# A decoder block on eight cores: GLA value weights applied to summed rows of x, own tokens projected with tokens stationary

## What was changed

The GLA values of earlier chunks are no longer projected. For each of the 7 earlier chunks, raw rows of x (tokens stationary) are multiplied by decayed keys (256 columns), and the seven products are summed in PSUM; the sum, times the norm's gain, is split and multiplied once by the value weights, which gives the state at entry. The decay of a token goes to the end of the past, by sums over later chunks. Keys of all tokens, and q, g and v of the own tokens, are projected with the tokens stationary and two tiles of weights (256 columns) moving. Weights pass through a ring with 3 places for high parts and 4 for low parts (the raw weights land where the low part is then written), in half-unit order; the order of the tiles changes.

```diff
--- before.py
+++ after.py
...
-STATE_TILES = [(n, f) for n in ("gla_lo", "gla_k", "gla_v", "lo", "k", "v") for f in range(IN_TILES[n][1])]
-OWN_TILES = [(n, f) for n in ("gla_q", "gla_g", "r", "g_lo") for f in range(IN_TILES[n][1])]
-OWN_BEHIND = ("gla_k1", "gla_k1", "gla_v0", "gla_v0", "gla_v1", "gla_v3", "v0", "v1", "v2", "v3", "v3")
-PLAN = [(name, f, whole) for state in STATE_TILES for (name, f), whole in
-        [(state, True)] + [(own, False) for own, behind in zip(OWN_TILES, OWN_BEHIND) if behind == f"{state[0]}{state[1]}"]]
+PLAN = [(name, f, name not in ("gla_q", "gla_g", "r", "g_lo")) for name, (_, n) in IN_TILES.items() for f in range(n)]
...
+UNITS = ([("gla_k", 0, 0), ("gla_k", 0, 1), ("lo", 0, None)]
+         + [(name, f, half) for name, f in (("gla_q", 0), ("gla_g", 0), ("gla_g", 2)) for half in range(2)]
+         + [("k", f, None) for f in range(RT)] + [("gla_v", f, half) for f in (0, 2) for half in range(2)]
+         + [(name, f, None) for f in range(RT) for name in ("v", "r")] + [("g_lo", 0, None)])
...
+HI_SLOTS, LO_SLOTS = 3, 4
...
-                        sp.wait_ge(w_split, 2 * (n - RAW + 1))
-                    sp.dma_start(w[:, n % RAW], w_in[n + 1].rearrange("p (k f) -> p k f", f=P)).then_inc(w_landed[n % RAW], 16)
+                    name, f, part_of = UNITS[n]
+                    slot, before_it = LO_PLACE[n]
+                    if before_it is not None:
+                        sp.wait_ge(multiplied, done_count(before_it))
...
+                def rows_times(out, c, kt, whi, wlo):
+                    hi, lo = (x[:, kt, c * P:(c + 1) * P] for x in (h_hi, h_lo))
+                    for m, (a, b) in enumerate(((hi, whi), (lo, whi), (hi, wlo))):
+                        ins = g_mm(out, a, b, start=(kt == 0 and m == 0), stop=(kt == KD - 1 and m == 2))
+                    return ins
+                def keys_of(c, woven=None):
+                    chunk_split(pe, c)
                     for kt in range(KD):
...
+                        if c == 0 and kt % 2 == 0:
+                            half_split(kt // HKT, kt % HKT // 2)
+                        ins = rows_times(key_b(c), c, kt, *moving_weights(kt // HKT, kt % HKT))
+                        if c == LAST and kt == HKT - 1:
+                            ins.then_inc(multiplied, 1)
+                        if c == LAST and kt == KD - 1:
+                            ins.then_inc(multiplied, 1)
+                        if woven is not None:
+                            woven(kt)
+                    if c % 2 and c < LAST:
+                        ins.then_inc(keys_done, 1)
+                def own_pair(name, f, out, states=None):
+                    for part_of in range(2):
+                        n = UNIT_AT[name, f, part_of]
+                        for kt in range(HKT):
+                            if kt % 2 == 0:
+                                half_split(n, kt // 2)
+                            whi, wlo = moving_weights(n, kt)
+                            at_kt = part_of * HKT + kt
+                            if states is not None:
+                                pe.wait_ge(outer_split, at_kt + 1)
+                                pair = slice(states * P, (states + 1) * P)
+                                for m, (a, b) in enumerate(((g_hi[:, at_kt, pair], whi), (g_lo[:, at_kt, pair], whi),
+                                                            (g_hi[:, at_kt, pair], wlo))):
+                                    g_mm(states_b[:, states, :], a, b, start=(at_kt == 0 and m == 0),
+                                         stop=(at_kt == KD - 1 and m == 2))
+                            ins = rows_times(out, LAST, at_kt, whi, wlo)
+                        ins.then_inc(multiplied, 1)
...
+                def own_cums():
+                    pe.wait_ge(logged, 2)
+                    for f in range(GF):
+                        ins = g_mm(own_cum_b[:, f, :], la[:, LAST, f * P:(f + 1) * P], k.const["cums"][:, 0:CUM],
+                                   start=True, stop=True)
+                    ins.then_inc(own_summed, 1)
+                def suffix(c):
+                    if c == PAST - 1:
+                        pe.wait_ge(after_made, 1)
+                    if c == 1:
+                        pe.wait_ge(raised, 3)
+                    ins = g_mm(suffix_b[:, c, :], after, la[:, c, :], start=True, stop=(c == PAST - 1))
+                    if c < PAST - 1:
+                        rest = la[:, PAST - 1, :] if c == PAST - 2 else later[:, c, :]
+                        if c < PAST - 2:
+                            pe.wait_ge(later_summed, PAST - 2 - c)
+                        ins = g_mm(suffix_b[:, c, :], k.const["ones"], rest, start=False, stop=True)
+                    if c in (0, 2):
+                        ins.then_inc(suffix_summed, 1)
...
+                def outer_product(c):
+                    if c == 0:
+                        pe.wait_ge(raised, 5)
+                        pe.wait_ge(keys_split, 2)
+                    pe.wait_ge(x_split, c + 1)
+                    for d in range(KD):
+                        for m, (a, b) in enumerate(((x_hi[:, c % 2, d, :], key_hi[:, c, :]), (x_lo[:, c, d, :], key_hi[:, c, :]),
+                                                    (x_hi[:, c % 2, d, :], key_lo[:, c, :]))):
+                            ins = g_mm(outer_b(d), a, b, start=(c == 0 and m == 0 and d % 2 == 0),
+                                       stop=(c == PAST - 1 and m == 2), skip_group_check=True)
+                    ins.then_inc(outer_done, 1)
...
+                def values(pair):
+                    if pair:
+                        pe.wait_ge(entered, pair)
+                        pe.wait_ge(v_kept, pair)
+                    own_pair("gla_v", 2 * pair, v_own_b[:, pair * 2 * GV:(pair + 1) * 2 * GV], states=pair)
...
+                    if place == end_of("lo", 0):
+                        pe.wait_ge(keys_kept, PAIRS)
+                        own_pair("gla_q", 0, q_b)
+                        own_cums()
+                        for c in (6, 5, 4, 3, 2):
+                            suffix(c)
+                        own_pair("gla_g", 0, gate_b[:, 0:2 * GV])
+                        suffix(1)
+                        suffix(0)
+                        own_pair("gla_g", 2, gate_b[:, 2 * GV:])
+                    elif place == amid("k", 0):
+                        turn_own()
+                    elif place == end_of("k", 0):
+                        outer_product(0)
+                    elif place == amid("k", 1):
+                        outer_product(1)
+                        outer_product(2)
+                    elif place == end_of("k", 1):
+                        outer_product(3)
+                    elif place == amid("k", 2):
+                        outer_product(4)
+                        outer_product(5)
+                    elif place == end_of("k", 2):
+                        outer_product(6)
+                    elif place == amid("k", 3):
+                        scores()
+                        values(0)
+                    elif place == end_of("k", 3):
+                        values(1)
...
+                def round_x(c):
+                    if c == 0:
+                        act.wait_ge(summed, 1)
+                    elif c == 1:
+                        act.wait_ge(strips_done, NC)
+                        chunk_split(act, NC - 1)
+                    else:
+                        act.wait_ge(outer_done, c - 1)
+                    copy(x_hi[:, c % 2, :, :], tok[:, c, :].rearrange("p (f t) -> p f t", t=P)).then_inc(x_rounded, 1)
...
+                def round_outer():
+                    act.wait_ge(outer_done, PAST)
+                    for d in range(KD):
+                        fn(g_hi[:, d, :], outer_b(d), ACT.Copy, scale=k.par["norm_mix_g"][:, d:d + 1]).then_inc(outer_rounded, 1)
+                def keep_v(pair):
+                    act.wait_ge(multiplied, done_count(UNIT_AT["gla_v", 2 * pair, 1]))
+                    cols = slice(pair * 2 * GV, (pair + 1) * 2 * GV)
+                    fn(v_own[:, cols], v_own_b[:, cols], ACT.Copy, scale=own_rstd).then_inc(v_kept, 1)
...
+                def sum_later():
+                    dve.wait_ge(logged, 2)
+                    for n, c in enumerate(range(PAST - 3, -1, -1)):
+                        former = la[:, PAST - 1, :] if n == 0 else later[:, c + 1, :]
+                        if n:
+                            dve.wait_ge(later_summed, n)
+                        tt(later[:, c, :], former, la[:, c + 1, :], ALU.add).then_inc(later_summed, 1)
+                def weigh_keys(some, n):
+                    dve.wait_ge(raised, n)
+                    for c in some:
+                        stt(out=keys_tok[:, c, :], in0=keys_tok[:, c, :], scalar=rstd_sq[:, c:c + 1], in1=decay[:, c, :],
+                            op0=ALU.mult, op1=ALU.mult).then_inc(weighted, 1)
+                def rest_keys(some, n):
```

(214 more changed lines are left out.)

528 lines of the change are left out of this document (246 added, 282 removed).

## The program it belongs to

```python
def gla_chunked(q, k, v, log_a):          # S_t = diag(a_t) S_{t-1} + k_t^T v_t, o_t = q_t S_t; chunked form
...
def hybrid_layer(x, mem, ...):
    h = rms_norm(x, norm_mix_g)           # x (1, 1024, 1024) float32
    z = h @ w_in                          # columns: GLA q 256, k 256, v 512, g 512, a_lo 16; RWKV r, k, v 512 each, lo 64+64, g_lo 128
    o_gla = gla_mixer(z[..., :N_GLA_COLS], gla_wa2, gla_ba, gla_norm_g)   # 4 heads, keys of 64, values of 128
    o_rwkv = rwkv7_mixer(z[..., N_GLA_COLS:], ...)                        # 8 heads of 64, token shift, recurrence
    x = x + jnp.concatenate([o_gla, o_rwkv], axis=-1) @ w_out
    x = x + memory_cross_attention(rms_norm(x, ...), rms_norm(mem, ...), wq_mem, wkv_mem, wo_mem)
    x = x + swiglu_ffn(rms_norm(x, norm_ffn_g), w_gate_up, w_down)
    return x                              # then a final rms_norm
```

## Baseline

| | us |
|---|---|
| time, median of 3 runs | 719.66 (714.73 to 723.89) |
| profiled execution, own time | 715.2 |
| its span on the slowest core (2) | 713.4 |
| TensorE busy / VectorE / ScalarE / GpSimd | 654.7 / 423.8 / 350.6 / 181.5 |

### Its profile

One profiled execution on the slowest core, in us unless ns is written; L12 is line 12 of the kernel. 1 busy time (PEld: TensorE's weight loads), 2 busy tenths in 40 slices (PEclk: granted clock), 3 DMA queues, 4 the chain that ended last, 5 costly groups with the idle time before them and its releaser, 6 DMA issues. The chain is left out here.

```text
span 713.4 us, 15078 instructions; the slowest of 8 cores (698.2 to 713.4 us)
## 1 busy us (share of the span) xinstructions
PE 654.7 (92%) x6494; PEld 550.4 (77%) x6494; DVE 423.8 (59%) x539; ACT 350.6 (49%) x498; POOL 181.5 (25%) x323
## 2 busy tenths in 40 slices
PE   5998999999999988879999999999998879999994
PEld 4997988877778776669788797788886656788883
DVE  4442130243376477775787878864446736698883
ACT  4525220222364346755656666433344524877772
POOL 1523431321123373633163362505000000000000
PEclk9999999999999999957999999999979999999998
DMA  8504121111002102700003002202118974599970
GB/s 259 171 30 134 51 68 59 60 34 56 29 30 68 60 5 68 244 12 9 11 10 128 12 11 64 77 10 67 69 53 269 327 288 172 189 324 336 346 283 30
DMA packets 33396, 80.68 MB, mean 113 GB/s; under 512 B 19713, under 2 KB 20914, under 8 KB 26546
## 3 DMA queue, kind: packets, MB, share of 16 engines
q1 hardware_dynamic: 33330, 79.72, 34.0%
HBM read 78.14 MB, written 1.57 MB: 112 GB/s over the span
## 5 line engine op out<-in xcount | busy, mean ns | idle before, releaser
L474 PE MATMUL banks<-proj_h_hi,proj_w_hi 128*128 128x512 f32 (+2 forms) x296 | 110.7, 374 | 0.9 <-DVE shared L852 0.9
L664 POOL TENSOR_TENSOR proj_w_lo<-proj_w,proj_w_hi 128x512 fp32r<-128x512 f32 x52 | 69.2, 1351 | 166.0 <-ACT proj_w_hi L534 165.8
L2553 DVE TENSOR_TENSOR tail_w_lo<-ring,tail_w_hi 128x2048 fp32r<-128x2048 f32 x43 | 97.8, 2290 | 19.9 <-ACT tail_w_hi L2471 19.7
L474 PE MATMUL banks<-proj_h_hi,proj_w_lo 128*128 128x512 f32 (+2 forms) x296 | 105.9, 358 | 0.0
L474 PE MATMUL banks<-proj_h_lo,proj_w_hi 128*128 128x512 f32 (+2 forms) x296 | 105.7, 357 | 0.0
L2471 ACT CAST tail_w_hi<-ring 128x2048 fp32r<-128x2048 f32 x43 | 82.1, 1918 | 23.3 <-PE banks L2351 16.9
L534 ACT CAST proj_w_hi<-proj_w 128x512 fp32r<-128x512 f32 x52 | 29.7, 620 | 107.0 <-PE banks L474 97.5
L1862 POOL TENSOR_TENSOR shared<-shared 64x14 f32<-64x14 f32 (+6 forms) x112 | 37.7, 336 | 122.0 <-DMA shared<-raw_blocks 114.0
L474 PEld LDWEIGHTS banks<-proj_h_hi,proj_w_hi 128*128 128x128 f32 x296 | 56.6, 191 | 9.5 <-DVE shared L852 1.1
L474 PEld LDWEIGHTS banks<-proj_h_hi,proj_w_lo 128*128 128x128 f32 x296 | 56.2, 190 | 8.7
L474 PEld LDWEIGHTS banks<-proj_h_lo,proj_w_hi 128*128 128x128 f32 x296 | 56.5, 191 | 7.6 <-issue 0.2
(11 more groups left out here) (408 smaller groups left out, 1557.0 us busy)
## 6 DMA issues: line engine op xcount, KB each, us to landing
ring<-in_units SPq DMA_DIRECT2D x53, 1024.0 KB, 11.7
proj_w<-in_w_in SPq DMA_DIRECT2D x26, 512.0 KB, 4.0
z_rwkv<-in_x SPq DMA_DIRECT2D x8, 512.0 KB, 9.9
mem_early_tok<-in_mem SPq DMA_DIRECT2D x2, 512.0 KB, 6.6
consts<-in_consts SPq DMA_DIRECT2D x1, 514.0 KB, 12.9
raw_blocks<-consts SPq DMA_DIRECT2D x8, 64.0 KB, 2.2
shared<-raw_blocks SPq DMA_DIRECT2D x8, 64.0 KB, 2.3
solved_blocks<-shared SPq DMA_DIRECT2D x8, 64.0 KB, 1.9
```

The source lines that it names most:

```text
L474: mm = nc.tensor.matmul(bank[:, u, h, 0:width], a[:, u, kt, :], b[:, kt, cols], start=(kt == 0 and m == 0), stop=(kt == KD - 1 and m == 2))
L664: nc.gpsimd.tensor_tensor(w_lo[:, n % 2, ks], w[:, n % RAW, ks], w_hi[:, n % 2, ks].bitcast(F32), ALU.subtract).then_inc(w_split, 1)
L2553: tt(w_lo[:, u, :], ring.unit(dve, n, UNIT)[:, 0, :], w_hi[:, u, :].bitcast(F32), ALU.subtract).then_inc(w_split, 1)
```

## Measured

The edit saved 3.1% of the run time.

The changed kernel took 693.74 us, median of 4 runs (692.85 to 698.5), against 719.66 us before (714.73 to 723.89). Some executions of either kernel run a few per cent longer while the cores of one die show a lower clock (one before took 765.51 us); medians, ratios and intervals here leave such runs out. The ratio is 0.9686, 95% interval 0.9593 to 0.978: faster by 3.1%, about 22.6 us. A second comparison on another chip gave 0.9676 (0.9628 to 0.9724).

The account below looks back on a forecast made before the run. The prediction took TensorE's queue to bound the changed stage: 29 us less work, less 5 us for new waits, plus 3 us of old idle time, net 27 us, giving 692 us, range 683 to 705.

Parts of the forecast that it names:

- TensorE bounds the stage: Changed stage, 80 to 200 us: TensorE is busy throughout, so its queue time is the price and later work waits in order.
- about 17 us more each: VectorE and ScalarE, from splitting x: about 17 us more each, beside stretches where they are busy under half.
- The sum of 29 us less TensorE work: TensorE: 11.8 us saved on value tiles, 7.1 on own q and g tiles, 10 on chunk steps and cumulative products.
- as priced from the projected keys before: TensorE: matmuls of 256 columns cost 0.12 us each, the spacing of the projected keys' 192 matmuls.
- the bound of 0.65: TensorE: 13 new fp32 products of 256 columns take at most 0.65 us each, likely less.
- the 3 of an old idle time that the forecast gave back: TensorE between 50 and 80 us: 3 us regained of the 3.8 us it idled there.
- 5 us for new waits: q and g units, used up faster than ScalarE and GpSimd split them, and the first value unit: 5 us lost.
- The 7.1 us forecast for q and g: Six own tiles of q and g, 15.7 us, become 72 matmuls of 256 columns, 8.6 us: 7.1 saved.
- The way to the other side: Outer products wait for x splitting, weights starve, the clock falls: some 45 us of waits, near 735 us; slower given 0.03.

## Review

### Why the prediction was right

The forecast was 692 us with a range of 683 to 705, 27 us under the kernel before; the changed kernel took 693.74 us, 0.9686 of the time before (0.9593 to 0.978), about 22.6 us less. The main cause is less work in TensorE's queue, in a stage where that queue is the bound: TensorE's busy time fell from 654.7 to 625.8 us, 28.9 us, and the first RWKV value tile was drained 25.1 us earlier (mean of eight cores). With the seven outer products issued twice, the stage grew by 20.3 us for 168 matmuls of 0.12 us, so time in that queue passed through in full, and the time of the kernel rose to 0.9989 of the time before. The bound and the work came out as forecast; the waits did not, and the total lies near the forecast partly by luck, as a faster tail stands against them.

- *TensorE bounds the stage.* Right. From 110 to 200 us it is busy for the whole stretch after the change too, and the doubled products show that nothing is hidden behind another engine. The forecast gave VectorE and ScalarE about 17 us more each; over the whole kernel it was 8.0 and 10.6, and it cost nothing there.
- *The sum of 29 us less TensorE work.* Right in total, and in the terms that the traces show. A product of one chunk of x with its keys took 2.87 us for 24 matmuls, as priced from the projected keys before. An fp32 product of the suffix sums (the decay from a token to the end of the past) took 0.43 us, under the bound of 0.65. Almost without the new waits, with GpSimd filling the low parts of the q, g and first key weights with zeros, the first value tile stood at 179.3 us against 211.3 before. That is 32.0 us earlier, as much as the 29 of work and the 3 of an old idle time that the forecast gave back, though 2.2 us of waits were left in it.
- *5 us for new waits*, on the weights of q and g, the logarithms and the first value unit. Too small at its own place and incomplete; no wait shows for the logarithms or the first value unit. In the changed kernel the first value tile came 6.9 us later than without GpSimd's splitting. Between 76 and 90 us TensorE waited 6.3 us for low parts of q, g and key weights, and went on at half clock (0.50 from 90 to 95 us on the slowest core); cutting GpSimd's work brought the first key tile 6.9 us forward too. The 7.1 us forecast for q and g through wide matmuls were given back whole: with 128 columns a matmul, 7.5 us more queue time, the waits were gone, the clock stayed at 1.00 and the first key tile came 1.8 us earlier. A unit of weights used up in 1.44 us (12 matmuls) cannot be fed by an engine that takes 2.5 us or more to split one.
- *Not foreseen: the move of the GLA norm.* Before, it was done while VectorE had room; now its reciprocal (3.35 us) and two products (1.9 us) end late in VectorE's queue, and TensorE's queue waits for the result just ahead of the first RWKV gram products (the small products of keys with keys that open the chunk work). TensorE waited 2.7 us on every core, and the clock stood at 0.66 to 0.89 from 200 to 215 us. From the first value tile to the last own tile the kernel took 60.2 us before and 68.5 after (67.3 in a second execution). With the reciprocal cut the stretch took 63.4.
- *Not foreseen either: GpSimd's place at the last own tile.* The 3.2 us that are left of that stretch come with a wait for the low part of its weights, which the kernel before did not have: 1.6 to 2.9 us on six cores after the change, 1.7 to 2.9 us on all eight with the reciprocal cut, with half clock behind it each time. No run cut this wait, so its price is read from the trace alone.
- *The misses were partly offset.* From the last own tile to the end the kernel took 434.0 us before and 428.9 after, though nothing there was changed. Why is open. The same tail took 431.1 us in a second execution of the changed kernel and 433.8 with the outer products issued twice, so much of the 5.1 us is what one execution differs from another; the forecast had no term for it. In mean times of the eight cores the account is: 32.0 us of work and old idle time, less 6.9 and 8.3 us for the new waits with their half clock, plus 5.1 us in the tail, 21.9 us; the ends of the spans lie 21.8 us apart.
- *The way to the other side*, x chunks paced by their splitting, with some 45 us of waits, did not happen: up to 250 us no wait of TensorE for a split chunk of x shows in the trace.

The first two waits together are worth more than their length: with most of the one on GpSimd and all of the one on the norm cut, on the same chip, the time went from 692.06 to 680.42 us. On the slowest cores that was 5.7 us less waiting (6.3 us cut to 3.3, and 2.7 us gone). It was worth 11.6 us by these medians and about 10 by the ratios; the rest is the half clock behind the waits.

On the clock: behind the 2.7 us wait the granted clock of the slowest core was 0.53 and 0.50 for ten microseconds, and with the wait gone it was 1.00. The Trainium skill, "TensorE: Matmul & The Clock Gate", section "HAM oscillation — how this bites in real kernels", says that a long enough wait between bursts of matmuls makes the next burst start throttled. By that rule, the trace agrees for the changed kernel, where half clock followed on all eight cores; with q and g in matmuls of 128 columns the same wait of 2.65 us was followed by full clock on six of eight, and why is open.

On the gain of moving 256 columns instead of 128: before the change, own tiles of 24 matmuls of 128 columns took 2.62 us, or 0.11 us each, hardly less than the 0.12 of twice the columns. The Trainium skill, on the same page, section "LDWEIGHTS (loading the stationary operand)", puts a load of P columns at P / 1.2 ns, for 128 columns an estimate of 107 ns. The measured weight loads took 188 ns each in the records, longer than that, and overlapped, with starts 112 ns apart.

### What to carry to other kernels

Where TensorE's queue is full, price a change by the start-to-start time of the same shape already in the trace times the count; here that gave the work to within a few microseconds. Then, for every group of matmuls made shorter, compare the time in which one unit of its operands is used up with the time that the slowest engine takes to prepare it, and for every step moved on another engine ask what TensorE waits for at the new place. Charge each such wait at its length, and name a range up to twice that for the clock: here a wait of 2.65 us cost 2.2 us where full clock followed and 3.6 to 5.5 us where half clock did.

### What the runs showed of the hardware

In the changed kernel one wait of 2.65 us, after a stretch in which TensorE was busy all the time, was followed by half clock on every core, for 3.4 us on three of them and 10.2 us on five. With q and g in matmuls of 128 columns the same wait was followed by full clock on six cores. With the low parts of the q, g and first key weights filled with zeros, 1.8 us of wait before the first key tile was followed by full clock on all eight. Fewer matmuls can finish later when their weights come slowly: 144 narrow matmuls without a wait let the first key tile finish 1.8 us earlier than 72 wide ones with 6.3 us of waits.
